# First head projected for one block alone, selection spread one stage per dot, and a hand-written start of the gathers

**Trace summary.** The page is one execution under the profiler, slowest core; times in us unless marked ns, Lnnn a source line. Parts: engine busy times, 40 slices in busy tenths (PEclk is TensorE's granted clock), DMA queues, the critical chain, the costliest instruction groups (busy, mean ns, idle before and its releaser), DMA issues.

```text
span 1887.6 us, 16206 instructions
## 1 busy us (share of the span) xinstructions
PE 1564.6 (83%) x5380; PEld 917.5 (49%) x5383; DVE 1095.0 (58%) x1519; ACT 399.6 (21%) x558; POOL 864.1 (46%) x1149
## 2 busy tenths in 40 slices
PE   7999999999988987777777777777777777878896
PEld 6998888788844542222222222322222223333485
DVE  4667546554955755556565555655556565554664
ACT  4445445331011110101101011011111101111243
POOL 3000000001675756666666767666666765576200
PEclk9999999999999999999999999999999999999998
DMA  7444545856799999999999999999999999999851
GB/s 229 157 157 158 177 147 168 291 199 256 278 404 421 421 419 419 422 421 422 422 422 422 422 421 421 421 422 422 422 422 422 422 422 421 421 420 416 323 201 67
DMA packets 126353, 648.31 MB, mean 343 GB/s; under 512 B 10076, under 2 KB 10184, under 8 KB 59736
## 3 DMA queue, kind: packets, MB, share of 16 engines
q0 software_dynamic: 74688, 541.59, 69.5%
q1 hardware_dynamic: 51408, 105.91, 16.3%
q10 hardware_dynamic: 200, 0.06, 0.0%
HBM read 645.42 MB, written 2.10 MB: 343 GB/s over the span
## 4 chain that ended last, share of the span: by engine, by line
POOL 31%; PE 29%; issue 18%; DMA 15%; DVE 4%; ACT 1%; DVEq 1%; POOLq 0%; ACTq 0%; SPq 0%
PE acc L1414 16%; DMA v_ring<-in_peer_v_dram,idxv 13%; POOL u_ring L477 9%; POOL v_ring L484 9%; POOL tick L483 9%; PE acc L1427 4%; POOL tick L476 3%; PE acc L1657 3%; PE mix L1414 2%; DMA u_ring<-in_peer_u_dram,idxu 2%; PE mix L1657 1%; DVE u_ring L1214 1%; PE acc L1607 1%; PE mix L1470 1%; POOL tick L447 1%
## 5 line engine op out<-in xcount | busy, mean ns | idle before, releaser
L1214 DVE CUSTOM_DVE_ANT_0 u_ring<-u_ring,xn 128x2048 f32<-128x2048 f32 x256 | 586.6, 2292 | 471.7 <-DMA u_ring<-in_peer_u_dram,idxu 470.3
L1657 PE MATMUL mix<-v_ring,diag 128*128 128x512 f32 x1024 | 479.1, 612 | 145.8 <-DMA v_ring<-in_peer_v_dram,idxv 135.3
L1657 PE MATMUL acc<-v_ring,diag 128*128 128x512 f32 x960 | 442.3, 605 | 138.6 <-DMA v_ring<-in_peer_v_dram,idxv 135.3
L1657 PEld LDWEIGHTS mix<-v_ring,diag 128*128 128x128 f32 x1024 | 188.5, 193 | 420.1 <-issue 249.9
L1657 PEld LDWEIGHTS acc<-v_ring,diag 128*128 128x128 f32 x960 | 174.7, 191 | 403.4 <-issue 224.9
L483 POOL TENSOR_TENSOR tick<-tick 128x1 f32<-128x1 f32 x240 | 212.8, 887 | 322.2 <-PE mix L1657 170.4
L477 POOL DMA_INDIRECT u_ring<-in_peer_u_dram,idxu x256 | 260.9, 1019 | 40.6 <-issue 36.0
L709 ACT ACTIVATE diag<-ident,wgt 128x128 f32<-128x128 f32 x240 | 92.3, 398 | 829.5 <-PE mix L1657 448.5
L484 POOL DMA_INDIRECT v_ring<-in_peer_v_dram,idxv x240 | 243.0, 1013 | 37.7 <-issue 7.0
L846 DVE TENSOR_TENSOR w_lo<-raw,w_hi 128x2048 fp32r<-128x2048 f32 x62 | 142.1, 2292 | 148.5 <-ACT w_hi L547 147.6
L547 ACT ACTIVATE w_hi<-raw 128x2048 fp32r<-128x2048 f32 x64 | 122.5, 1914 | 212.7 <-PE acc L1414 146.9
(11 more groups left out here) (299 smaller groups left out, 1449.8 us busy)
## 6 DMA issues: line engine op xcount, KB each, us to landing
raw<-in_w_in_dram SPq DMA_DIRECT2D x48, 1024.0 KB, 5.1
raw<-in_w_out_dram SPq DMA_DIRECT2D x16, 1024.0 KB, 5.3
raw<-in_w_ple_gate_dram SPq DMA_DIRECT2D x16, 1024.0 KB, 5.1
raw<-in_peer_query_dram SPq DMA_DIRECT2D x5, 1024.0 KB, 5.1
qw_u<-in_peer_query_dram SPq DMA_DIRECT2D x4, 1024.0 KB, 14.3
qw_v<-in_peer_query_dram SPq DMA_DIRECT2D x4, 1024.0 KB, 9.7
u_ring<-in_peer_u_dram,idxu POOLq DMA_INDIRECT x256, 16.0
v_ring<-in_peer_v_dram,idxv POOLq DMA_INDIRECT x248, 14.9
```

The lines of the kernel that those rows point to most:

```text
L1214: V.tensor_tensor_reduce(out=u_ring[:, k % DEEP, :], in0=u_ring[:, k % DEEP, :], in1=xn2[:, b, :], scale=1.0, scalar=0.0, op0=ALU.mult, op ...
L1657: ins = T.matmul(pairs[j // 2][:, (j % 2) * CW:(j % 2 + 1) * CW], diag[:, k % DEEP, :], v_ring[:, k % DEEP, j * CW:(j + 1) * CW], start=Fa ...
```

**Timings so far.**

| what | value |
|---|---|
| median of three runs | 1891.07 us (1890.78 to 1891.27) |
| profiled execution | 1889.44 us, span 1887.6 us |
| PE, DVE, ACT, POOL busy | 83%, 58%, 21%, 46% |
| queue of the gathers (q0) | 541.59 MB, 69.5% of the DMA engines' span |
| one dot (L1214, 128x2048) | 2292 ns, 256 of them |
| last matmul of the mixer's last chunk ends | about 430.2 us |
| `xn2` of block 0 written (L1231) | 438.78 us, 2.35 us long |
| first dot starts (L1214) | 465.95 us |
| stretch at 419 to 422 GB/s | about 530 to 1700 us |

**Reference program.**

```python
def block(xb):
    q = (xb @ w_query).reshape(PEER_BLOCK, PEER_HEADS, 2, PEER_QDIM // 2).astype(jnp.float32)
    sc = jnp.einsum('thpd,hpkd->thpk', q, sub_keys.astype(jnp.float32))
    sv, si = lax.top_k(sc, PEER_TOPK)
    cand = (sv[:, :, 0, :, None] + sv[:, :, 1, None, :]).reshape(PEER_BLOCK, PEER_HEADS, PEER_TOPK * PEER_TOPK)
    cidx = (si[:, :, 0, :, None] * N_KEYS + si[:, :, 1, None, :]).reshape(PEER_BLOCK, PEER_HEADS, PEER_TOPK * PEER_TOPK)
    top_s, pos = lax.top_k(cand, PEER_TOPK)
    idx = jnp.take_along_axis(cidx, pos, axis=-1)
    g = jax.nn.softmax(top_s, axis=-1)
    a = jax.nn.gelu(jnp.einsum('thkd,td->thk', expert_u[idx], xb).astype(jnp.float32))
    return jnp.einsum('thk,thkd->td', (g * a).astype(xb.dtype), expert_v[idx])
```

**Modification.**

- TensorE projects head 0 for block 0 alone first (128 columns, into a PSUM set of its own) and scores it; block 1 of head 0 then runs interleaved with head 1. Five heads, not six, come ahead of the expert products.
- ScalarE takes the scores of all later heads out of PSUM (VectorE did), and squares three quarters of `h` for the norm before the last chunk is in.
- VectorE runs one selection stage per dot from dot 2 on, where it ran two per dot in dots 5 to 10.
- GpSimd's first two groups are written out: no `tick` instructions in them, 12 u rows, then v rows of group 0 once `q_ready` is 4, in turn with the last four u rows; the second group's u rows then go with the remaining v rows.
- The load of the final norm's gains moves from SP to the end of GpSimd's list.

The diff, cut to its core:

```diff
-        EARLY = 6
+        EARLY = 5
+        AHEAD = 12
...
+        first_set = 1 - M["tQ3"] % 2
+        first_q, first_sc = mix[first_set][:, 0:2 * P], mix[first_set][:, CW:CW + 2 * NK]
...
-                sp.wait_ge(xn2_ready, NB)
-                sp.dma_start(nrow[:, :], norm_final.partition_broadcast(P)).then_inc(nfin_in, 16)
...
+                def row_u(g, e, k):
+                    pool.wait_ge(u_free, g * TOPK + k + 1)
+                    nc.gpsimd.indirect_dma_start(
+                        u_ring[:, k % DEEP, :], None, u_rows,
+                        bass.IndirectOffsetOnAxis(idxu[:, e, k:k + 1], 0)).then_inc(u_in[k % DEEP], 16)
...
+                def first_group():
+                    pool.wait_ge(idx_ready, 1)
+                    nc.gpsimd.tensor_copy(idxu[:, 0, :], idxn[:, :]).then_inc(idx_taken, 1)
+                    pool.wait_ge(idx_taken, 1)
+                    for k in range(AHEAD):
+                        if k < DEEP - 1:
+                            pool.wait_ge(u_slot_read, k + 1)
+                        if k == DEEP - 1:
+                            pool.wait_ge(q_ready, 2)
+                        row_u(0, 0, k)
+                        if k == DEEP - 1:
+                            nc.gpsimd.tensor_copy(idxv[:, 1, :], idxu[:, 0, :]).then_inc(idx_moved, 1)
+                    pool.wait_ge(idx_moved, 1)
+                    pool.wait_ge(q_ready, 4)
+                    for k in range(DEEP):
+                        row_v(0, 1, k)
+                        row_u(0, 0, AHEAD + k)
+                def second_group():
+                    pool.wait_ge(idx_ready, 2)
+                    nc.gpsimd.tensor_copy(idxu[:, 1, :], idxn[:, :]).then_inc(idx_taken, 1)
+                    pool.wait_ge(idx_taken, 2)
+                    for k in range(TOPK):
+                        row_u(1, 1, k)
+                        if k >= DEEP:
+                            row_v(0, 1, k)
...
-                step(0, 0, True, False)
-                step(1, 1, True, True)
+                first_group()
+                second_group()
                 with pool.Fori(2, PH, 2) as g:
...
+                pool.wait_ge(xn2_ready, NB)
+                pool.dma_start(nrow[:, :], norm_final.partition_broadcast(P)).then_inc(nfin_in, 16)
...
+                act.wait_ge(h_chunk, ND - 1)
+                for b in range(NB):
+                    act.drain()
+                    act.activation(xn2[:, 0, 0:3 * CW], h[:, b, 0:3 * CW], ACT.Square, accum_out=stat[:, 24 + b:25 + b]).then_inc(ssq_ready, 1)
                 act.wait_ge(h_ready, NB)
                 for b in range(NB):
                     act.drain()
-                    rms_square(h[:, b, :], xn2[:, 0, :], 1, b)
+                    act.activation(xn2[:, 0, 0:CW], h[:, b, 3 * CW:], ACT.Square, accum_out=stat[:, 2 + b:3 + b]).then_inc(ssq_ready, 1)
...
+                def take_first_query():
+                    act.wait_ge(q_first, 1)
+                    act.activation(qt_of(0)[:, :, 0:P], first_q.rearrange("p (a t) -> p a t", t=P), ACT.Copy).then_inc(qt_first, 1)
 
                 def take_query(hh):
 
                     act.wait_ge(q_ready, hh + 1)
                     if hh >= 2:
                         act.wait_ge(score_ready, hh - 1)
-                    act.activation(qt_of(hh), q_bank(hh).rearrange("p (a t) -> p a t", t=S), ACT.Copy).then_inc(qt_ready, 1)
+                    first = P if hh == 0 else 0
+                    act.activation(qt_of(hh)[:, :, first:], q_bank(hh).rearrange("p (a t) -> p a t", t=S)[:, :, first:],
+                                   ACT.Copy).then_inc(qt_ready, 1)
+                def take_scores(hh):
+                    act.wait_ge(score_ready, hh + 1)
+                    for b in range(hh == 0, NB):
+                        ins = act.activation(sc[:, b * PH + hh, :], score_bank(hh)[:, b * 2 * NK:(b + 1) * 2 * NK],
+                                             ACT.Copy, scale=stat[:, 18 + b:19 + b])
+                    ins.then_inc(score_taken, 1)
...
+                take_first_query()
+                softmax_top(0)
                 take_query(0)
-                softmax_top(0)
-                for hh in range(1, EARLY):
+                take_query(1)
+                take_scores(0)
+                take_scores(1)
+                for hh in range(2, EARLY):
                     take_query(hh)
+                    take_scores(hh)
...
+                def take_first_scores():
+                    dve.wait_ge(score_first, 1)
+                    V.tensor_scalar(sc[:, 0, :], first_sc, stat[:, 18:19], None, ALU.mult).then_inc(score_first_taken, 1)
...
-                take_scores(0)
+                take_first_scores()
                 dve.drain()
                 top_k(0)
                 dve.drain()
                 current_top(0)
-                products(0, 0, range(0, 5))
-                take_scores(1)
-                for k in range(5, 11):
+                products(0, 0, range(0, 2))
+                dve.wait_ge(score_taken, 2)
+                for k in range(2, TOPK):
                     products(0, 0, (k,))
-                    top_k_stage(1, 2 * (k - 5))
-                    top_k_stage(1, 2 * (k - 5) + 1)
-                products(0, 0, range(11, 13))
-                take_scores(2)
-                products(0, 0, range(13, 15))
-                take_scores(3)
-                products(0, 0, range(15, TOPK))
+                    if k - 2 < STAGES:
+                        top_k_stage(1, k - 2)
                 weights(0)
...
-                one_group(1, 0, (4, 5))
-                for hh in range(EARLY, PH):
-                    one_group(hh - EARLY + 2, 0, (hh,))
+                for g in range(1, PH - EARLY + 2):
+                    dve.wait_ge(score_taken, g + 2)
+                    one_group(g, 0)
+                dve.wait_ge(score_taken, PH)
...
+                def first_query(q):
+                    if q == 0:
+                        last = max(m for m in range(n_before_peer) if m % 2 == first_set)
+                        pe.wait_ge(mix_free[first_set], last // 2 + 1)
+                    pe.wait_ge(tq_ready, q + 1)
+                    return query(0, range(KQ * q, KQ * q + KQ), (0,))
+                def first_pair(q):
+                    ins = query(0, range(KQ * q, KQ * q + KQ), (1,))
+                    if q == NQ - 1:
+                        ins.then_inc(q_ready, 1)
+                    ins = query(1, range(KQ * q, KQ * q + KQ))
+                    ins.then_inc(u_slot_read if q < NQ - 1 else q_ready, 1)
+                def score(hh, blocks):
+                    for b in blocks:
+                        for a in range(2):
+                            into = first_sc if hh == b == 0 else score_bank(hh)[:, b * 2 * P:(b + 1) * 2 * P]
+                            ins = T.matmul(into[:, a * P:(a + 1) * P], qt_of(hh)[:, a, b * P:(b + 1) * P],
+                                           keyst[:, hh * 2 + a, :], start=True, stop=True)
+                    return ins
...
-                query(0, range(0, KQ))
+                    score(hh, range(hh == 0, NB)).then_inc(score_ready, 1)
+                for q in range(NQ - 1):
+                    first_query(q)
                 transpose_h(ND - 1)
-                query(0, range(KQ, KT))
-                scores(0)
-                for hh in range(1, EARLY):
+                first_query(NQ - 1).then_inc(q_first, 1)
+                pe.wait_ge(acc_free[0], gG // 2)
+                query(0, range(0, KQ), (1,))
+                pe.wait_ge(keyst_ready, 1)
+                pe.wait_ge(qt_first, 1)
+                score(0, (0,)).then_inc(score_first, 1)
+                query(1, range(0, KQ)).then_inc(u_slot_read, 1)
+                for q in range(1, NQ):
+                    first_pair(q)
+                for hh in range(2, EARLY):
                     query(hh, range(0, KQ))
-                    if hh > 1:
-                        scores(hh - 1)
-                    query(hh, range(KQ, KT))
+                    if hh == 2:
+                        scores(0)
+                    scores(hh - 1)
+                    query(hh, range(KQ, KT)).then_inc(q_ready, 1)
                 scores(EARLY - 1)
```

More of the change, by code:

```diff
@@ L235, in build @@
         q_ready, qt_ready = sem("q_ready"), sem("qt_ready")
+        q_first, qt_first, score_first, score_first_taken = (
+            sem(n) for n in ("q_first", "qt_first", "score_first", "score_first_taken"))
         score_ready, score_taken = sem("score_ready"), sem("score_taken")
@@ L464, in step @@
                         tock(3)
-                        if isinstance(g, int) and g == 1:
-                            pool.wait_ge(q_ready, 4)
                     for i in range(TOPK + lead):
@@ L469, in step @@
                             k = i
[L470 to L474, removed]
                             pool.wait_ge(u_free, g * TOPK + k + 1)
@@ L486, in step, with row_v @@
```

(92 more changed lines are left out.)

**Outcome.** Change in run time: -0.42%.

The changed kernel takes 1881.85 us (median of six runs, 1880.91 to 1883.49) against 1890.92 us of the kernel before, measured beside it (six runs, 1886.67 to 1893.88). The ratio is 0.9958, 95% interval 0.9945 to 0.9970, so the gain is 0.42% or about 8 us (9.1 us between the medians). The profiled span went from 1887.6 to 1879.4 us. The forecast was 1877 us, a gain of 14: the direction was right, the size too large.

A forecast was written before the change was run, and what follows sets the result against it. Row gathers at 420 GB/s (2.50 us per row) set the pace from 540 us on; 9 us lost instead of 18 to 21, plus 4 us earlier, gave about 14 us less: 1877 us, range 1869 to 1886.

The forecast's parts named there:

- The hole before the stream is full: Before 540 us the gather stream drops to 292 GB/s at its start and 119 at 510 to 520 us.
- the 57.8 us from 460.12 to 517.91: Sixteen u rows take 57.8 us where 40 would do, so about 18 us are lost before v rows and group 1 join.
- The first gather: Block 0's head 0, projected 128 columns wide: first score about 3 us earlier, first gather near 456, 4 us earlier.
- The early v rows: Group 0's v rows start near 495, when head 3 is projected, before group 0's dots are over at about 513.
- 9 us lost instead of 18 to 21, 4 us earlier: about 14 us: Start of the stream: 12 rows (30 us) go out from 456 to 495; gain about 14 us, less any loss later.
- the loss after 495 us: "Less any loss later": a reservation on the 14 us gain, after v rows start near 495; no size given.
- the two gains of its sum: First gather 4 us earlier, and 9 us lost instead of 18 to 21 as v rows join near 495.
- The forecast that narrow passes cost less: Head 0 of block 0: a 128-column pass takes 0.14 us against 0.22 for a wide one.
- the way to the slower side (1897 us): Narrow passes cost as much as wide, pushing head 1's score, third dot, second index list past 525 us; slower by over 0.2%: 0.05.

**Why the prediction had the direction and missed the size.**

The main cause of the gain, as far as a run shows it, is the smallest item of the change: the ticks that the hand-written start leaves out. In the kernel before, nothing of group 1 could be gathered until GpSimd had worked off the last u row of group 0, two copies of index lists and its tick instructions; each tick is 0.19 us alone but up to 2.34 us when it meets one of VectorE's dots. With nothing but the ticks of the first two groups removed, those before each gather and those around the copies, the kernel before fell from 1890.1 to 1885.0 us (ratio 0.9971, 0.9960 to 0.9982). That is 5.1 us, where the whole change brings 9.1 by the same measure (medians), or 0.29% of 0.42% by the ratios. In single traces, counted from the last matmul of the mixer to the start of gather group 3, it is 3.2 of 8.0 us.

**The hole before the stream is full was the right place.** The forecast said that gathers set the pace from 540 us on and that the end moves with the moment at which they become full. In the two traces the whole 8.0 us arise between the mixer's last matmul and the start of group 3; the rest of the span is 1216.4 us before and 1215.9 after. But the forecast took the 57.8 us from 460.12 to 517.91 as the time of sixteen u rows. The sixteenth went out at 509.69, and 517.91 is the first row of group 1: the 8.2 us between them were GpSimd's own list of ticks and copies, which the forecast did not price.

**The first gather came 5.5 us earlier, where 4 were forecast, but this is worth nothing by itself.** With the first score put back by 3.5 us of TensorE work, the changed kernel took 1879.1 us against 1881.9: no loss. In its trace the first dot came 3.7 us later, counted from the end of the mixer, the third dot 2.3 us later, and the v rows at the same time, 62.1 us: they wait for head 3, and that wait takes up what is left of the delay.

**The early v rows came when forecast (492 us against 495), but brought nothing by themselves.** They were expected to carry about 10 us. With v rows moved back to the second group, the kernel took 1881.0 us. They hold back the last four u rows, whose dots end at 520.9 us where 513 was forecast and 517.7 was measured before the change. Behind two of these dots stand the last selection stages of group 1, so its first row left 81.6 us after the start of the mixer's last matmul, against 76.8 with the v rows late. With both starts put back together it took 1882.6 us, 0.7 us above the changed kernel, which is within the noise, and 1.1 us longer in the trace.

**The step that failed is the sum, "9 us lost instead of 18 to 21, 4 us earlier: about 14 us".** Of the 14 us, about 4 were to come from the early gather and 10 from the early v rows; with both undone, 0.7 us were lost. And the loss after 495 us, which the forecast named, stood in the sum as nothing. Up to 492.4 us the count was good: 12 rows of 2.5 us in 37.8 us, about 8 us lost. After that two new holes opened: 180 GB/s at 490 to 500 us, or (421 - 180) x 10 / 421 = 5.7 us of stream, part of which lies before 492, and 257 GB/s at 530 to 540 us, or 3.9 us. As the trace has it, the second came since TensorE had no work for 14.08 us until the weights of group 0 were there, then took 5.78 us for its first pick, where the next took 3.60, and freed that pick's v slot late: GpSimd waited 3.85 us for it, with u rows queued behind. In the kernel before, the projection of a sixth head kept TensorE at work in this stretch, until 525.47 us; no run put that head back.

**What the forecast did not price brought more than what it did.** It named the ticks only for the first gather. Their place between the groups was in the trace. The spread of the stages, one instead of two per dot, shortened the span from dot 2 to dot 11 from about 33 to 28.4 us and is worth 2.8 us in the trace of the kernel before without ticks; its time there, 1884.6 us against 1885.0, does not confirm it. In the changed kernel, ticks put back before the gathers cost nothing (1880.8 us), since GpSimd waits there for the second index list in any case (4.44 us; 2.25 with the ticks). So ticks and the other edits overlap, and their shares hold for the order in which they were taken. That 1881.9 us lies within the 1869 to 1886 us that were forecast is in part luck: in the traces the two gains of its sum brought about 1 us, and what stood outside the sum the other 7.

**The forecast that narrow passes cost less held:** 48 of them took 5.52 us, 0.115 each, against 0.22 for wide ones, so the way to the slower side (1897 us) did not open.

What stays open: the shares of the spread and of the two early starts, each 1 to 3 us, rest on single traces; the times resolve 2 to 3 us. From the kernel before without ticks and with its stages spread to the changed kernel with both starts put back, the traces differ by 0.9 us (1884.6 and 1882.6 us in time). ScalarE's copies, the five heads ahead and the early squares stand in that difference together.

**What to carry to other kernels.**

When a stream becomes full only after a start-up, look for what each of its starters waits for next, and do not add gains when a later wait can take them up: undo each alone and both together. An instruction that takes 0.2 us alone can take ten times that beside a long two-input operation of another engine, so count such instructions at the place where the next group's first transfer waits for them. And compare traces from a common event, since what lies ahead of it can move by more than the effect sought.

**What the runs showed of the hardware.**

A GpSimd instruction of 0.2 us takes as long as the rest of a dot that has begun. In the kernel before the tick at 507.37 ends at 509.54, and the dot that began at 507.21 ends at 509.49; with the ticks left out of the first two groups of that kernel, the gather's own instruction took 2.74 us in that place, where others took 0.94. The Trainium skill, page "SBUF — State Buffer", section "Who interferes with whom", says that a VectorE instruction with two inputs from SBUF contends with a GpSimd instruction that reads SBUF. The Trainium skill, the same page, section "Summary: rules for kernel authors", says that the second of such a pair to issue is blocked until the first is done. By that rule, which the dot with its two inputs fits, the trace agrees for ticks and copies; it shows the same length for the gather instruction.

TensorE's clock fell while it had nothing to do. In the kernel after it was idle for 14.08 us before its first product of group 0, with 0.69 and 0.63 granted on average in the two windows from 510 to 530 us; in windows of 1 us the granted clock was 0.50 from 514 to 527 us, and 1.00 up to 513 and from 528 us on. Its weight loads there (start, length, engine, operation):

```profile
524.18 0.34 PEld L1743 LDWEIGHTS mix<-v_ring,diag 128*128 128x128 f32 x1 [0.52 <-issue]
...
525.04 0.34 PEld L1743 LDWEIGHTS mix<-v_ring,diag 128*128 128x128 f32 x1 [0.52 <-issue]
...
527.50 0.19 PEld L1743 LDWEIGHTS mix<-v_ring,diag 128*128 128x128 f32 x1 [0.42 <-issue]
...
527.93 0.19 PEld L1743 LDWEIGHTS mix<-v_ring,diag 128*128 128x128 f32 x1 [0.24 <-issue]
```

They come 0.86 us apart at first and 0.43 later: the first of the two levels is half of the second. The Trainium skill, page "TensorE: Matmul & The Clock Gate", section "What's actually happening", names them as 1.2 and 2.4 GHz, granted by how busy the engine has been; the trace agrees with the factor of two.
